# Toeplitz rows of an S5 branch in another order, its input issued by SP, and layer 1's preparation at a later gate

**Profiler page.** The page is one execution under the profiler, slowest core; times in us unless marked ns, Lnnn a source line. Parts: engine busy times, 40 slices in busy tenths (PEclk is TensorE's granted clock), DMA queues, the critical chain, the costliest instruction groups (busy, mean ns, idle before and its releaser), DMA issues.

```text
span 2002.0 us, 31584 instructions
## 1 busy us (share of the span) xinstructions
PE 1876.1 (94%) x11792; PEld 1591.1 (79%) x11792; DVE 1563.6 (78%) x1767; ACT 1198.4 (60%) x1277; POOL 364.9 (18%) x489
## 2 busy tenths in 40 slices
PE   7977799989998987999999999999999999999995
PEld 6866599979998976899877777777777777777774
DVE  6986697765545966877488888888888988889886
ACT  4343355444444452646476877777777776777775
POOL 7995109940000143000000000000000000000000
PEclk8998899989999997999799999999999999999998
DMA  5546754445555729455589999999999999999996
GB/s 186 171 121 164 148 174 153 165 148 181 179 179 157 212 84 244 110 173 169 220 332 353 382 364 369 373 364 382 355 369 367 373 380 356 370 363 378 381 352 237
DMA packets 98098, 527.54 MB, mean 264 GB/s; under 512 B 11863, under 2 KB 13431, under 8 KB 54359
## 3 DMA queue, kind: packets, MB, share of 16 engines
q1 hardware_dynamic: 86167, 488.69, 66.6%
q0 software_dynamic: 10784, 36.50, 8.0%
q10 hardware_dynamic: 1056, 1.08, 0.2%
HBM read 505.69 MB, written 20.54 MB: 263 GB/s over the span
## 4 chain that ended last, share of the span: by engine, by line
PE 76%; DVE 11%; issue 4%; DMA 4%; ACT 4%; POOL 0%; DVEq 0%; ACTq 0%; SPq 0%; POOLq 0%
PE bank L628 23%; PE bank L630 23%; PE bank L629 23%; DVE ring_parts L1423 2%; DMA out_ret_s<-zone 2%; DVE s5m_parts L1918 2%; DVE zone L1550 1%; PE bank L1000 1%; DMA zone<-in_sret 1%; PE bank L661 1%; ACT zone_parts L1364 1%; PE bank L954 1%; ACT ring_parts L1059 1%; DVE tmp L1614 1%; DVE zone L1446 0%
## 5 line engine op out<-in xcount | busy, mean ns | idle before, releaser
L1918 DVE TENSOR_TENSOR s5m_parts<-s5m,ring_parts 128x2048 fp32r<-128x2048 f32 x228 | 519.2, 2287 | 75.6 <-ACT ring_parts L1364 75.0
L1364 ACT ACTIVATE ring_parts<-s5m 128x2048 fp32r<-128x2048 f32 x228 | 431.7, 1917 | 87.0 <-DMA s5m<-in_experts 80.9
L1423 DVE TENSOR_TENSOR ring_parts<-ring,ring_parts 128x1024 fp32r<-128x1024 f32 x238 | 311.5, 1313 | 203.8 <-ACT ring_parts L1059 177.8
L628 PE MATMUL bank<-uT_parts,ring_parts 128*128 128x264 f32 x1312 | 388.4, 296 | 30.5 <-DVE uT_parts L1440 19.0
L629 PE MATMUL bank<-uT_hi,ring_parts 128*128 128x264 f32 x1312 | 382.4, 291 | 0.0
L630 PE MATMUL bank<-uT_hi,ring_parts 128*128 128x264 f32 x1312 | 381.2, 291 | 0.0
L628 PE MATMUL bank<-s5m_parts,work_parts 128*112 128x512 f32 x896 | 359.3, 401 | 1.1 <-DVE table_parts L1910 1.1
L1059 ACT ACTIVATE ring_parts<-ring 128x1024 fp32r<-128x1024 f32 x238 | 251.2, 1057 | 161.5 <-PE bank L630 125.7
L1918 DVE TENSOR_TENSOR s5m_parts<-s5m,zone_parts 128x2048 fp32r<-128x2048 f32 x112 | 256.0, 2289 | 54.8 <-ACT zone_parts L1364 54.7
L628 PEld LDWEIGHTS bank<-uT_parts,ring_parts 128*128 128x128 f32 x1312 | 257.8, 197 | 39.3 <-issue 35.7
L629 PEld LDWEIGHTS bank<-uT_hi,ring_parts 128*128 128x128 f32 x1312 | 258.5, 197 | 0.1
(11 more groups left out here) (333 smaller groups left out, 2997.9 us busy)
## 6 DMA issues: line engine op xcount, KB each, us to landing
s5m<-in_experts SPq DMA_DIRECT2D x340, 1024.0 KB, 6.6
ring<-in_weights SPq DMA_DIRECT2D x238, 512.0 KB, 3.3
work<-in_sret POOLq DMA_DIRECT2D x8, 512.0 KB, 7.1
zone<-in_sret POOLq DMA_DIRECT2D x8, 512.0 KB, 7.8
out_ret_s<-work POOLq DMA_DIRECT2D x8, 512.0 KB, 9.3
s5m<-kscr POOLq DMA_DIRECT2D x16, 256.0 KB, 13.2
out_ret_s<-zone POOLq DMA_DIRECT2D x8, 512.0 KB, 11.3
xT<-in_xT SPq DMA_DIRECT2D x1, 1056.0 KB, 5.1
```

The costliest lines, as they stand in the source:

```text
L628: pe.matmul(out, left[0], right[1], start=first, stop=False)
L1364: act.activation(high_slot(c), slot(c, s5m), ACT.Copy).then_inc(high_done, 1)
L1423: dve.tensor_tensor(weights(c, ring_parts), weights(c, ring), f32(weights_hi(c)), ALU.subtract).then_inc(low_done, 1)
L1918: dve.tensor_tensor(slot(c, s5m_parts), slot(c, s5m), f32(high_slot(c)), ALU.subtract).then_inc(low_done, 1)
```

**Starting point.**

- time, median of 3 runs: 2006.04 us (1994.47 to 2010.76)
- time of the profiled execution: 2003.79 us
- its span: 2002.0 us
- PE busy: 1876.1 us (94%)
- DVE busy: 1563.6 us (78%)
- ACT busy: 1198.4 us (60%)
- POOL busy: 364.9 us (18%)
- chain that ended last: PE 76%, DVE 11%, issue 4%, DMA 4%, ACT 4%
- S5 rows from DRAM, `s5m<-kscr`: 16 issues of 256 KB, 13.2 us from issue to landing

**Reference program.**

```python
z = rmsnorm(h) @ w_in
# S5: 32 groups of 16 channels, 64 complex states per group
h_t = lbar * h_{t-1} + bbar @ u_t              # prompt from 0, samples from their stored state
y   = Re(C h) + d * u;  s5 = gelu(y) * sigmoid(gelu(y) @ glu_w + glu_b)
# retention: 4 heads, keys 128 wide, values 256 wide
state = gamma * state + k v^T;  o = q @ state  # the samples have a (4, 128, 256) state each
# convolution: depthwise, width 31, layer norm, swish
h = h + (g0 * (s5 @ s5_proj) + g1 * (ret @ ret_proj) + g2 * (conv @ conv_proj)) @ w_out
h = h + ffn(rmsnorm(h))
```

**Patch.** The Toeplitz matrix is stored as (block offset, group, channel) in place of (group, block offset, channel), in SBUF and in `kscr`, so that each of the eight reads takes one run of 16 KB per partition where it took 32 runs of 512 bytes. ScalarE's evictions of the kk tiles and TensorE's right operand of the y tiles follow the new order. The ten loads of the S5 input `xin` go from GpSimd's queue to SP's, two for each weight chunk while the v tiles run. GpSimd adds the skip term and writes `kscr` ahead of the rotations (turns) and not behind them. VectorE does the samples' convolution ahead of the eight steps (it was in step 1) and the samples' S5 step in step 3 (it was ahead of them). Layer 1's preparation on GpSimd waits for tile fu 1 of layer 0's dense part in place of gl 3.

```diff
-        toep = s5m[:, 0:4096].rearrange("p (g x) -> p g x", g=G)
+        toep = s5m[:, 0:4096].rearrange("p (s g q) -> p s g q", s=S, g=G)
-        kscr = nc.dram_tensor("kscr", [G, GP, 2 * P], F, kind="Internal").ap()
+        kscr = nc.dram_tensor("kscr", [GP, (2 * S - 1) * G * GP], F, kind="Internal").ap()
...
+            zg = zscr.rearrange("(g p) t -> p g t", p=GP)
             for n in range(2, N_CHUNKS):
...
+                for l in range(DEPTH):
+                    step = n - RING - CHUNK_OF[(l, "k", 0)]
+                    if step == 0:
+                        sp.wait_ge(zscr_out, 16 * (l + 1))
+                        sp.wait_ge(xin_zero, 1)
+                    if 0 <= step < S // 2:
+                        for i in (2 * step, 2 * step + 1):
+                            sp.dma_start(xin[i * GP:(i + 1) * GP, :, 0:NC], zg[:, :, i * NC:(i + 1) * NC]).then_inc(xin_in, 16)
+                    if step == S // 2:
+                        sp.dma_start(xin[0:GP, :, NC:NC + NS], zg[:, :, SEQ:T]).then_inc(xin_in, 16)
+                        sp.dma_start(xin[P - GP:P, :, NC + NS:NC + 2 * NS], zg[:, :, SEQ:T]).then_inc(xin_in, 16)
...
-                            pe.matmul(o, xin[:, g, 0:NC + NS], toep[:, g, :], start=True, stop=False)
+                            pe.matmul(o, xin[:, g, 0:NC + NS], toep[:, :, g, :], start=True, stop=False)
...
-                        c = (4 * g2 + col) * 512
-                        last = act.activation(s5m[0:GP, c:c + 512], at(key)[32 * col:32 * col + GP, :], ACT.Copy)
+                        g = GJ * g2 + 4 * col
+                        last = act.activation(toep[0:GP, :, g:g + 4, :].rearrange("p s g q -> p g s q"),
+                                              at(key)[32 * col:32 * col + GP, :].rearrange("p (g s q) -> p g s q", g=4, s=S), ACT.Copy)
...
                 conv_ops(l, "si")
-                for i in range(4):
-                    evicted_by_act((l, "si", i))
...
-                add(hnew[:, :, :, :], hnew[:, :, :, :], si[:, :, :, NC + NS:NC + 2 * NS])
-                link(dve.memset(hst[:, :, :, 0:1], 0.0))
...
+                sampled_conv()
+                def sampled_step():
+                    for i in range(4):
+                        evicted_by_act((l, "si", i))
...
+                dve.wait_ge(h0_in, 16 * (l + 1))
+                link(dve.memset(hst[:, :, :, 0:1], 0.0))
                 for d in range(KD):
                     sweep(l, d - 2)
                     conv_ops(l, "os")
-                    if d == 1:
-                        sampled_conv()
+                    if d == 3:
+                        sampled_step()
...
-                    pool.wait_ge(mm_done, DONE[(l - 1, "gl", 3)])
+                    pool.wait_ge(mm_done, DONE[(l - 1, "fu", 1)])
...
-                pool.wait_ge(zscr_out, 16 * (l + 1))
-                zg = zscr.rearrange("(g p) t -> p g t", p=GP)
-                for s in range(S):
-                    pool.dma_start(xin[s * GP:(s + 1) * GP, :, 0:NC], zg[:, :, s * NC:(s + 1) * NC]).then_inc(xin_in, 16)
-                pool.dma_start(xin[0:GP, :, NC:NC + NS], zg[:, :, SEQ:T]).then_inc(xin_in, 16)
-                pool.dma_start(xin[P - GP:P, :, NC + NS:NC + 2 * NS], zg[:, :, SEQ:T]).then_inc(xin_in, 16)
...
+                for i in range(2):
+                    pool.wait_ge(*out_of((l, "kk", i)))
+                link(mul(dd, ident[0:GP, 0:GP].unsqueeze(1).broadcast_to(few), dskip[:, l, :].unsqueeze(2).broadcast_to(few)))
+                pool.tensor_tensor(toep[0:GP, 0, :, :], toep[0:GP, 0, :, :], dd, ALU.add).then_inc(kmat_ready, 1)
+                pool.wait_ge(kmat_ready, l + 1)
+                pool.dma_start(kscr[:, before:before + S * G * GP], s5m[0:GP, 0:S * G * GP]).then_inc(kscr_out, 16)
                 def first_turns():
...
                 pool.tensor_copy(spare[:, 0:1, 0:1], damp[:, 0:1].unsqueeze(2)).then_inc(turns_ready, 1)
-                for i in range(2):
-                    pool.wait_ge(*out_of((l, "kk", i)))
...
-                pool.dma_start(kscr.rearrange("g p x -> p g x")[:, :, P:2 * P], toep[0:GP, :, :]).then_inc(kscr_out, 16)
                 pool.wait_ge(kscr_out, 16 * (l + 1))
...
-                            pool.dma_start(toep[s * GP:(s + 1) * GP, :, :],
-                                           kscr.rearrange("g p x -> p g x")[:, :, P - GP * s:2 * P - GP * s]).then_inc(toep_in, 16)
+                            lo = before - s * G * GP
+                            pool.dma_start(s5m[s * GP:(s + 1) * GP, 0:S * G * GP], kscr[:, lo:lo + S * G * GP]).then_inc(toep_in, 16)
```

More of the change, by code:

```diff
@@ L1679, in sampled_conv @@
                         link(dve.tensor_scalar(cT[:, m, SEQ:T], cT[:, m, SEQ:T], vec(l, V_DWB, m), None, ALU.add))
+                sampled_conv()
[3 more added lines that the diff above has]
+                    dve.wait_ge(h0_in, 16 * (l + 1))
+                    if l > 0:
+                        dve.wait_ge(hstate_out, 32 * l)
+                    h0 = hst[:, :, :, NC:NC + NS]
+                    lb = [lw[:, w, l * GJ:(l + 1) * GJ] for w in (8, 9)]
+                    t = tmp[:, 0, 0:GJ * NS].rearrange("p (j b) -> p j b", j=GJ)
+                    wide = [P, GJ, NS]
+                    for ri in range(2):
+                        link(mul(hnew[:, ri, :, :], h0[:, ri, :, :], lb[0].unsqueeze(2).broadcast_to(wide)))
+                        link(mul(t, h0[:, 1 - ri, :, :], lb[1].unsqueeze(2).broadcast_to(wide)))
+                        link(dve.tensor_tensor(hnew[:, ri, :, :], hnew[:, ri, :, :], t, ALU.add if ri else ALU.subtract))
+                    add(hnew[:, :, :, :], hnew[:, :, :, :], si[:, :, :, NC + NS:NC + 2 * NS])
+                dve.wait_ge(h0_in, 16 * (l + 1))
+                link(dve.memset(hst[:, :, :, 0:1], 0.0))
                 for d in range(KD):
@@ L2012, in sliced_product @@
                 sliced(ALU.add, out[1], out[1], t)
-            link(pool.memset(s5m[0:GP, 0:G * P], 0.0))
-            pool.dma_start(kscr.rearrange("g p x -> p g x")[:, :, 0:P],
-                           s5m[0:GP, 0:G * P].rearrange("p (g x) -> p g x", g=G)).then_inc(zero_out, 16)
+            before = (S - 1) * G * GP
+            link(pool.memset(s5m[0:GP, 0:before], 0.0))
+            pool.dma_start(kscr[:, 0:before], s5m[0:GP, 0:before]).then_inc(zero_out, 16)
             pool.memset(xin[:, :, :], 0.0).then_inc(xin_zero, 1)
@@ L2110, in _ @@
                 pool.tensor_copy(spare[:, 0:1, 0:1], damp[:, 0:1].unsqueeze(2)).then_inc(turns_ready, 1)
-                for i in range(2):
-                    pool.wait_ge(*out_of((l, "kk", i)))
-                link(mul(dd, ident[0:GP, 0:GP].unsqueeze(1).broadcast_to(few), dskip[:, l, :].unsqueeze(2).broadcast_to(few)))
-                pool.tensor_tensor(toep[0:GP, :, 0:GP], toep[0:GP, :, 0:GP], dd, ALU.add).then_inc(kmat_ready, 1)
-                pool.wait_ge(kmat_ready, l + 1)
-                pool.dma_start(kscr.rearrange("g p x -> p g x")[:, :, P:2 * P], toep[0:GP, :, :]).then_inc(kscr_out, 16)
                 pool.wait_ge(kscr_out, 16 * (l + 1))
```

**Predicted.** TensorE was taken as the limit almost everywhere except the sampled state updates, which wait on reloads and stores. Gains of 20, 6.4 and 1.6 us made 28 us off 2006, so 1978 us, range 1960 to 1995.

**Outcome.** New time over old: 0.9962, so close to no change.

| | before | after |
|---|---|---|
| median, 20 runs each | 2002.49 us (1994.47 to 2010.76) | 1994.69 us (1989.20 to 1998.33) |
| ratio to before | | 0.9962, 95% interval 0.9953 to 0.9972 |
| profiled execution | 2003.79 us | 1989.37 us |

The kernel is 7.8 us faster by the medians, where 28 us were forecast.

A forecast was written before the change was run, and what follows sets the result against it.

The forecast's parts named there:

- the gate: Layer 1's preparation on GpSimd, started later: the dense layer has room for the moved work, worth 1 to 2 us.
- the order of the turns: State stage: kscr's write ahead of the turns hides its landing; first store about 6 us sooner in layer 0, no gain in layer 1.
- The half of the 39.5 us: Sampled outputs' waits for state updates in both layers, 39.5 us: about half, 20 us, taken as gain.
- The contiguous rows: Toeplitz loads in the state stage: contiguous 16 KB rows make 2 MB a layer cheaper, 4 to 9 us of DMA time.
- The fear that 16 long rows would take twice as long as 512 short pieces: Toeplitz loads spread worse over engines; each layer's reload chain grows some 15 us, ending near 2025 us; slower given 0.06.
- The input's 6.4 us: TensorE's wait for the S5 input: loads issued early by SP remove it, 6.4 us.

**Why the prediction was wrong.**

The change made the kernel 0.38% faster, 7.8 us by the medians, where 28 us were forecast. It is the sum of a gain of 9 to 13 us from the gate (the later start of layer 1's preparation on GpSimd), a gain of about 3 from the contiguous Toeplitz rows and a loss of about 7 from the order of the turns. The prediction had the gate at 1 to 2 us, the loss not at all, and 20 us from shorter waits for the state updates that did not come. That the time still lies just inside the stated range, 1960 to 1995 us, is luck: a gain that the prediction had at a fraction of its size made up for a loss that it did not have.

**The gain is the gate.** The prediction gave 1 to 2 us to the later start of layer 1's preparation on GpSimd, with the argument that the dense layer has room for it. The room was right, the size was not: with this one line changed the kernel took 1987.93 us, 13.4 us (11.0 to 15.8) below before, and with this line alone put back the changed kernel took 9.2 us more (6 to 12). What it missed was not where the work goes but whom it had slowed. Before, GpSimd worked from 299 to 425 us, under layer 0's merge of the branches and its output projection, where VectorE splits the weights that TensorE needs. VectorE's subtraction of two 128x1024 operands in SBUF took 1625 ns there and 1224 ns with GpSimd quiet. From the convolution's norm to the next norm it was 78.1 us and became 69.2, and the dense part behind it 207.9 and became 204.3, together 12.6 us; the four traces with the old gate take 284.9 to 286.1 us for the two parts, the four with the new one 273.0 to 273.5. In the first part TensorE lost 4.1 us by standing idle and 4.9 us by a lower granted clock (0.93 for 1.00), which fell to the 1.2 GHz level behind a wait of 3.7 us for VectorE. The share of busy time said that VectorE had room; the mean time of one instruction said that it was being held up. The Trainium skill, in "SBUF — State Buffer", section "Who interferes with whom", says that a VectorE instruction with two SBUF inputs contends with a GpSimd instruction that reads SBUF. By that rule the trace agrees in most groups: 932 against 427 ns for two inputs in SBUF, and 420 against 428 ns where one of them is in PSUM; one group with two inputs in SBUF lost little, 472 against 434 ns. In its new place GpSimd's work slows VectorE as well (in 125 us of layer 0's dense part VectorE is busy 82.8 us with 84 instructions, before 67.8 with 87), but there TensorE is busy 124.6 of 125 us and doesn't wait for it.

**The loss is the order of the turns.** The prediction said that with the write of `kscr` ahead of the turns the first store of a state would start some 6 us sooner in layer 0, and that layer 1 would gain nothing. It saw the turns' new wait for the kk tiles in layer 1 and counted no loss for it, and in layer 0 it left this wait out. GpSimd runs its program in order, and the first store waits for all that stands ahead of it there: in layer 0 its data were ready at 159.9 us, and it began at 174.7. GpSimd stood idle 7.75 us in layer 0 and 10.24 us in layer 1 until the kk tiles were evicted, and then ran 19 to 20 us of turns that before had not waited for these tiles. The first store came 2.4 us later in layer 0, and in layer 1 9 us later behind the same loads. With this order alone moved, the kernel before took 7 us more (ratio 1.0035, 1.0021 to 1.0049); with it put back, the changed kernel took 7 us less.

**The half of the 39.5 us was not there.** The prediction took back half of the time that the sampled outputs wait for the state updates, 39.5 us, as one lump of 20 us. These waits rose to 44.2 us. From the first store to the last reload the DMA engines are 0.97 to 0.99 busy, so a stage that starts its stores later ends later; the fifth step of layer 0 began at 187.11 us, against 186.79 before, although the first had come 5.9 us sooner. That the first store moves the end was shown by moving it: with the turns put first and the first store let go ahead of the landing of `kscr`, it came 7.2 and 11.2 us sooner than in the changed kernel, the stage's end 6.4 and 7.5 us sooner, and the kernel took 1975.62 us.

**The contiguous rows** were put at 4 to 9 us of DMA time a layer. A Toeplitz read did land sooner (10.3 us for 13.2), and from the first store to the last reload layer 0 took 38.4 us with the new rows alone, for 43.9 and 41.7 in two traces with the old ones. But with the rows alone the kernel gained 3.0 us in all, 0.8 to 5.2: the mechanism was right, and the size, taken from the average rate of the stage, too large. The fear that 16 long rows would take twice as long as 512 short pieces did not come true.

**The input's 6.4 us** went as a wait and not as time. TensorE then waited 4.3 us at the same place, until just after ScalarE had evicted the last kk tile at 148.1 us (the profile names no releaser), and what came sooner behind it was waited away at the first reload. SP's loads and the new order on VectorE were not run alone; gate, rows and order give -13.4 - 3.0 + 7.0 = -9.4 us against -7.6 for the whole, which leaves them nothing that can be told from zero.

**What to carry to other kernels.**

Where an engine both computes and issues DMAs, look for the first transfer of the chain that sets the end, and read what stands ahead of it in that engine's program, waits included: a hidden landing of 4 us isn't worth a wait of 10. Compare the mean time of one instruction in a stretch with GpSimd busy and in one with GpSimd quiet before calling GpSimd's work free. When a change has several parts, run the small ones alone: here one line gave more than the whole.

**What the runs showed of the hardware.**

VectorE and GpSimd slow each other, both ways. While GpSimd multiplied and added without a pause, VectorE's instructions with two operands in SBUF took 1.33 times as long at 128x1024 (1625 ns for 1224) and 2.2 times in one group at 128x264 (932 for 427), but only 1.09 times in another of that size (472 for 434); with one operand in PSUM they took no longer (420 for 428). GpSimd's multiplication of 16x512 took 4.10 us while VectorE ran taps of the convolution (3.76 us, in the same place, with the order alone moved), and 1.04 us ahead of the change, when VectorE's instructions read a PSUM bank.

Behind a wait of TensorE of 3.7 us the granted clock was 0.50, the 1.2 GHz level, and 11 matmuls took the 2 us in which 18 or 19 ran at 1.00: such a wait can cost more than its own length.

The stage in which the DMA engines are the limit differs by 2 to 4 us between traces of the same code in it (97.5 and 101.5 us from the eviction of the first kt tile to the store of the S5 state, 43.9 and 41.7 us from the first store to the last reload), about as much as the rows are worth.
